# Weights laid out by tile, x loaded turned, and the sampled tokens' retention states updated inside the second FFN

## The chip, the cores and the metric

The program runs on all 8 cores of one Trainium2 chip, with no traffic between them. Each core has one of the 8 prompts (2048 tokens) and 16 of the 128 sampled tokens. The metric is the device time in microseconds of the slowest core. A core has TensorE (PE; PEld is its weight load), VectorE (DVE), ScalarE (ACT), GpSimd (POOL) and SyncE (SP). The first four compute; POOL and SP also issue the DMAs, POOL all those that turn float32 into bfloat16 on the way.

## The reference

One layer, for two groups of tokens with the same weights:

```
h <- LN1(alpha*h + 0.5*SwiGLU_1(h))
h <- LN2(alpha*h + W_o[ sig(ga)*(A(h) W_ao) + sig(gb)*(R(h) W_ro) ])
h <- LN3(alpha*h + 0.5*SwiGLU_2(h))

swiglu(x): gate, up = split(x @ w_up); return (silu(gate) * up) @ w_down      # 1024 -> 2*2816 -> 1024
A: grouped-query attention over a window of 128 (8 heads, 2 kv heads, 64 wide)
R: retention, 4 heads of 128x128; per head: S' = gamma*S + k^T v ; o = q S' ; then group norm and a swish gate
```

All of q, k, v of both mixers, the retention gate and both branch gates come out of one projection `w_in`. For the prompt R runs in chunks of 128 tokens that carry a state from one to the next. Each sampled token has its own state (4 x 128 x 128 float32, 256 KB), which is read, updated and written back, and its own key and value cache.

## The kernel before

A core's prompt is worked on in two halves (`blk` 0 and 1) of 8 tiles of 128 tokens; the 16 sampled tokens are a ninth tile (`SMP`) of the first half. Each half goes through three stages: `f1` (first FFN), `m` (mixers, gates, output projection) and `f2` (second FFN). Activations that feed matmuls lie turned in `hT` (features on partitions, tokens in columns).

An FFN's up part has 22 column blocks j of w_up, each for three groups of tiles: group 0 is tiles 0 and 1 (256 columns, 272 with the sampled tokens), groups 1 and 2 have 384 columns. One (j, group) is a *unit* (`up_unit`): 8 matmuls for the gate half, 8 for the up half, a silu on ACT (L825) and a product on DVE (L1093). `up_units` lists the units: the first four j for one group after the other, then all groups of each j. The down part (`down`, L419) is 44 matmuls of 512 columns a tile, followed by a layer norm on DVE with one step on POOL.

The up weights come in pairs of j, 2 MB of float32 as two DMAs with runs of 1 KB, into three buffers (`load_up`, L1319); `load_dn` (L1323) brings two rows of blocks of w_down, in runs of 4 KB. POOL issues both, one `load_dn` with each `load_up`, and `load_up` waits until the units of the pair three before are done. x comes by rows (`xb`, L1328); TensorE turns it (`tr_x`, L397) and ACT copies it to `hT`: at the start for the first half, between the down projections of `f2` for the second.

The mixers run over the tiles s = 0 to 7, with all engines' programs written out in order: scores (L476), the rotation of q and k on POOL (L1355 to L1365), softmax on ACT and DVE, the retention of the chunk. In the first half the sampled tokens ride along: `smp_slot(s)` does a step of their attention, and `SMP_AT` puts two or three of the 16 states in each s. For a state, SP loads it (`Sp`) and a row of values spread over 128 partitions (`vbc`), with three buffers each; POOL multiplies `vbc` with k (L1381), DVE makes gamma*S + kv (L1221), TensorE multiplies the new state with q in float32 (L600), ACT copies the result out, and SP stores the state, waits for the store to land and loads the state three on. The rotation tables (`rot`) come by SP too, in the same queue.

The gates come next (`chunk`, L658): for each group of tiles, eight column blocks f, with the weights in four pairs (`load_pair`: 3 MB of float32 in five DMAs, L1336 to L1341), then the output projection (`out_proj`, L673). In the first half the groups go in the order 1, 2, 0 (`b_order`), so that the sampled tokens come last. The first pair is issued by POOL after tile 5, the others later, each when its place in SBUF is free.

Of the kernel before, what the change touches and what calls it, by code (L numbers as in the profile page):

```python
# [6 lines left out]
F32 = mybir.dt.float32  # L7
# [5 lines left out]
NCORES = 8  # L13
# [4 lines left out]
NP2 = NJ // 2  # L18
NS = 16
# [93 lines left out]
def tiles_of(blk):  # L113
    return [SMP, 0, 1, 2, 3, 4, 5, 6, 7] if blk == 0 else [0, 1, 2, 3, 4, 5, 6, 7]


def groups_of(blk):

    return [(0, 272, [SMP, 0, 1]) if blk == 0 else (16, 256, [0, 1]), (272, 384, [2, 3, 4]), (656, 384, [5, 6, 7])]
# [6 lines left out]
def b_order(blk):  # L126
    return [1, 2, 0] if blk == 0 else [0, 1, 2]


def up_units(blk, which):  # L130

    gs = [0, 1, 2] if which == 0 else b_order(blk)
    return [(j, g) for g in gs for j in range(4)] + [(j, g) for j in range(4, NJ) for g in gs]


def last_unit(blk, which, jp):
    return max(i for i, (j, g) in enumerate(up_units(blk, which)) if j // 2 == jp)


def ln_list():  # L140
    out = []
    for blk in range(2):
        out += [(blk, "f1", t) for t in tiles_of(blk)]
        out += [(blk, "m", t) for g in b_order(blk) for t in groups_of(blk)[g][2]]
        out += [(blk, "f2", t) for t in tiles_of(blk)]
    return out
# [16 lines left out]
SMP_AT = {1: (0, 1), 2: (2, 3), 3: (4, 5), 4: (6, 7), 5: (8, 9, 10), 6: (11, 12, 13), 7: (14, 15)}  # L163


def emit(C):
# [9 lines left out]
    xs = din("xs", [NS, D])  # L176
    ck = din("ck", [NS, 128, 128])
    cv = din("cv", [NS, 128, 128])
    st_in = din("st", [NS, 4, 128, 128])
    relb = din("relb", [32, 8])  # L180
    w_in = din("w_in", [D, 4864])
    sinks = din("sinks", [8])
    w_ao = din("w_ao", [512, D])
    w_ro = din("w_ro", [512, D])
    w_o = din("w_o", [D, D])
    wup_d = [din("f1u", [D, 2 * DFF]), din("f2u", [D, 2 * DFF])]
    wdn_d = [din("f1d", [DFF, D]), din("f2d", [DFF, D])]
# [7 lines left out]
    sp_out = dout("sp", [4, 128, 128])  # L195
    kws = dout("kws", [NS, 128, 128])
    vws = dout("vws", [NS, 128, 128])
    ss_out = dout("ss", [NS, 4, 128, 128])
# [5 lines left out]
    with ExitStack() as es:  # L204
# [63 lines left out]
        smS = A.alloc([128, 8], F32, "smS")  # L268

# [5 lines left out]
        wup = [A.alloc([128, 8, 2, 256], BF16, "wup") for _ in range(3)]  # L275
# [8 lines left out]
        wkv = at(c0_ + 16384, [128, 8, 256], BF16, "wkv")  # L284
        R = Region(a0, b0)
        orT = R.alloc([128, 8, NCOL], BF16, "orT")
        Ssc = R.alloc([128, 8, 260], F32, "Ssc")
        Pm = R.alloc([128, 8, 264], BF16, "Pm")
        PT = R.alloc([128, 2, 2, 512], BF16, "PT")
# [4 lines left out]
        kaT = R.alloc([128, 16 + 9 * 128], BF16, "kaT")  # L294
        va = R.alloc([128, 9, 128], BF16, "va")
        qh = R.alloc([128, 4, 128], BF16, "qh")
# [7 lines left out]
        Sp = [R.alloc([128, 4, 128], F32, "Sp") for _ in range(3)]  # L304
        vbc = [R.alloc([128, 4, 128], F32, "vbc") for _ in range(3)]
        qsS = [R.alloc([128, 4, 128], F32, "qsS") for _ in range(2)]
        oP = R.alloc([128, 4, 2, 64], BF16, "oP")
        kvout = R.alloc([128, 256], F32, "kvout")
        kvb = R.alloc([128, 256], BF16, "kvb")
        qkT32 = R.alloc([128, 8, NS], F32, "qkT32")  # L310
# [3 lines left out]
        oTs = R.alloc([128, 4, NS], F32, "oTs")  # L314
        vr32 = at(s0, [128, 512], F32, "vr32")
        Wk, Wv, KT = [at(c0_ + 20480 + i * 4096, [128, NS, 128], BF16, n) for i, n in enumerate(("Wk", "Wv", "KT"))]

        wpr = [at(o, [128, 24, 256], BF16, "wpr") for o in (c0_ + 20480, c0_ + 8192, u0, a0 + 16640)]
        th = [[at(u0 + 12288 + (2 * i + k) * 1536, [128, 384], F32, "th") for k in range(2)] for i in range(2)]
        wo = at(b0, [128, 8, D], BF16, "wo")  # L320
        mT = [at(o, [128, 8, 384], BF16, "mT") for o in (u0 + 18432, b0 + 16384)]

        xb = [at(c0_ + i * 2048, [128, D], BF16, "xb") for i in range(9)]
        G = at(c0_ + 18432, [128, 8, 256], F32, "G")
        Lsb = at(c0_ + 18432 + 8192, [8, 512], F32, "Lsb")
        TTs = at(c0_ + 18432 + 8192 + 2048, [8, 128], F32, "TTs")
# [28 lines left out]
        def _(e):  # L355
# [35 lines left out]
            def tr_x(blk, i):  # L391
                t = tiles_of(blk)[i]
                P, col = place(t)
                e.wait_ge(*done("d_xb%d" % i, blk))
                b = half(take(("xtr", blk, i), ("xhT", blk, i)))
                for kc in range(8):
                    ins = e.transpose(out=b[:, kc * 128:kc * 128 + P], in_=xb[i][0:P, kc * 128:(kc + 1) * 128], identity=idb[0:P, 0:P])  # L397
                ins.then_inc(*mark("xtr", blk, i))

            def up_unit(blk, which, u):  # L400
                j, g = up_units(blk, which)[u]
                col, n, tl = groups_of(blk)[g]
                e.wait_ge(*done("d_wup%d" % (j // 2 % 3), blk, which, j // 2))
                for hf in range(2):
                    b = take(("up", blk, which, u, hf), ("silu" if hf == 0 else "act", blk, which, u))
                    for kc in range(8):
                        ins = e.matmul(ps[:, b, 0:n], lhsT=wup[j // 2 % 3][:, kc, hf, j % 2 * 128:j % 2 * 128 + 128],  # L407
                                       rhs=hT[:, kc, col:col + n], start=(kc == 0), stop=(kc == 7))
                    ins.then_inc(*mark("up", blk, which, u, hf))
# [1241 lines left out]

_CACHE = {}


# [35 lines left out]
```

## Time and profile before

| | before |
|---|---|
| time, median of 3 runs | 1667.47 us (1667.05 to 1900.33) |
| profiled execution | 1667.02 us, span of its slowest core 1665.5 us |
| TensorE busy | 1491.0 us, 90% of the span |
| VectorE, ScalarE, GpSimd busy | 671.0, 450.8, 484.0 us |
| DMA queue of POOL | 164288 packets, 102.81 MB, 47.9% of 16 engines |
| DMA queue of SP | 40080 packets, 75.16 MB, 15.2% |
| first half: start and up 1, down 1, mixers and gates, up 2, down 2 | 0 to 204, to 292, to 657, to 827, to 917 us |
| second half: the same | to 1070, to 1149, to 1412, to 1580, to 1656 us |

A busy TensorE is one that has a matmul in flight, and its clock is granted in two levels, 1.2 and 2.4 GHz; in the stage table PEclk is the granted share, 1.00 for the full clock all the time. GB/s of the POOL queue count what is written, that is half of the float32 bytes that are read. The first half has the sampled tokens in all three stages, the second has none, so the two halves can be compared stage by stage.

### The profile page before, as it was taken

How to read it: one execution, taken by the hardware profiler on the slowest of the kernel's cores; microseconds unless marked ns; L12 is line 12 of the kernel's file. 1: busy time of each engine (PE TensorE's matmuls, PEld its weight loads, DVE VectorE, ACT ScalarE, POOL GpSimd, SP SyncE). 2: the span in 40 equal slices, each digit the busy share in tenths (PEclk: the TensorE clock that was granted, in tenths of full speed). 3: DMA queues.
4: the chain of work that ended last, by engine and by line, in shares of the span. 5: the costliest groups of instructions: out<-in, count | busy, mean ns of one | idle time of the engine just before them, and what ended most of it. 6: DMA issues, size and time to landing. Idle time of an engine off the chain costs nothing.

```text
span 1665.5 us, 28308 instructions; the slowest of 8 cores (1648.9 to 1665.5 us)
## 1 busy us (share of the span) xinstructions
PE 1491.0 (90%) x9842; PEld 900.1 (54%) x9842; DVE 671.0 (40%) x1240; ACT 450.8 (27%) x957; POOL 484.0 (29%) x508
## 2 busy tenths in 40 slices
PE   3899999887647898899999999999987899799997
PEld 2566644545434464566644666545555555466643
DVE  0122155466543355222155322255787345322255
ACT  1211212455432232311100111112777232311100
POOL 2112031565543233122111114012667323212011
PEclk8999999988668999999999999999999999999999
DMA  9599397314486425799373798953008716798422
GB/s 137 71 178 123 55 142 198 108 29 106 98 143 100 70 83 106 145 156 146 58 135 110 135 132 114 124 143 127 9 9 107 106 64 127 146 133 116 63 77 89
DMA packets 204504, 179.78 MB, mean 108 GB/s; under 512 B 27528, under 2 KB 172840, under 8 KB 204336
## 3 DMA queue, kind: packets, MB, share of 16 engines
q0 software_dynamic: 164288, 102.81, 47.9%
q1 hardware_dynamic: 40080, 75.16, 15.2%
q8 instruction: 85, 1.39, 0.3%
q14 instruction: 51, 0.42, 0.1%
HBM read 250.71 MB, written 32.10 MB: 170 GB/s over the span
## 4 chain that ended last, share of the span: by engine, by line
PE 77%; DMA 6%; POOL 5%; DVE 5%; issue 4%; ACT 2%; SPq 0%; POOLq 0%; DVEq 0%; ACTq 0%
PE ps L407 37%; PE ps L419 19%; PE ps L658 8%; PE ps L442 4%; PE ps L673 3%; DMA ss<-Sp 2%; DMA wup<-f1u 2%; PE ps L432 1%; DMA vbc<-vscr 1%; POOL qs L1359 1%; PE ps L388 1%; DMA wpr<-w_ro 1%; DMA rot<-consts 1%; DVE hx L1073 1%; POOL tB L1356 1%
## 5 line engine op out<-in xcount | busy, mean ns | idle before, releaser
L407 PE MATMUL ps<-hT,wup 128*128 128x384 bf16 (+2 forms) x4224 | 627.2, 312 | 36.2 <-DMA wup<-f1u 19.2
L407 PEld LDWEIGHTS ps<-hT,wup 128*128 128x128 bf16 x4224 | 415.9, 99 | 246.0 <-issue 43.7
L1093 DVE TENSOR_TENSOR actT<-sg,ps 128x384 bf16<-128x384 f32 (+2 forms) x264 | 134.9, 513 | 517.1 <-PE ps L407 509.9
L419 PE MATMUL ps<-wdn,actT 128*128 128x512 bf16 (+1 forms) x1496 | 326.8, 379 | 3.8 <-DVE actT L1093 3.8
L825 ACT ACTIVATE sg<-ps 128x384 f32<-128x384 f32 (+2 forms) x264 | 120.7, 459 | 513.4 <-PE ps L407 508.1
L419 PEld LDWEIGHTS ps<-wdn,actT 128*128 128x128 bf16 (+1 forms) x1496 | 144.6, 97 | 177.4 <-issue 6.0
L1395 POOL TENSOR_TENSOR mvL<-mvL,cst 128x1 f32<-128x1 f32 (+1 forms) x51 | 73.5, 1441 | 405.7 <-DVE mvL L1082 405.7
L1073 DVE SCALAR_TENSOR_TENSOR hx<-ps,hx 128x1024 f32<-128x1024 f32 (+1 forms) x51 | 62.4, 1223 | 196.4 <-PE ps L419 129.5
L658 PE MATMUL ps<-hT,wpr 128*128 128x384 bf16 (+2 forms) x768 | 131.4, 315 | 6.2 <-DMA wpr<-w_ro 5.8
L1319 POOL DMA_DIRECT2D wup<-f1u x44 | 39.3, 907 | 256.0 <-PE ps L407 256.0
L658 PEld LDWEIGHTS ps<-hT,wpr 128*128 128x128 bf16 x768 | 75.5, 100 | 45.5 <-issue 9.1
L1319 POOL DMA_DIRECT2D wup<-f2u x44 | 39.3, 898 | 189.8 <-PE ps L407 188.3
L957 ACT ACTIVATE th<-ps 128x384 f32<-128x384 f32 (+2 forms) x96 | 43.7, 459 | 148.7 <-PE ps L658 147.3
L806 ACT CAST hb<-hx 128x1024 bf16<-128x1024 f32 (+1 forms) x34 | 35.5, 1045 | 172.4 <-DVE hx L1086 172.4
L1244 DVE SCALAR_TENSOR_TENSOR th<-th,ps 128x384 f32<-128x384 f32 (+2 forms) x96 | 46.5, 510 | 82.7 <-PE ps L658 60.7
L1086 DVE SCALAR_TENSOR_TENSOR hx<-hx,mvL,lb 128x1024 f32<-128x1024 f32 (+1 forms) x51 | 65.5, 1284 | 31.1 <-POOL mvL L1395 31.1
L673 PE MATMUL ps<-wo,mT 128*128 128x512 bf16 (+1 forms) x272 | 66.5, 402 | 12.7 <-POOL mT L1390 10.2
L851 ACT ACTIVATE Pm<-Ssc,nm 128x257 bf16<-128x257 f32 (+1 forms) x128 | 63.2, 502 | 45.7 <-DVE nm L1129 45.7
L658 PE MATMUL ps<-orT,wpr 128*128 128x384 bf16 (+2 forms) x384 | 72.9, 313 | 1.8 <-DVE oP L1139 1.8
L1390 POOL TENSOR_TENSOR mT<-th,th 128x384 bf16<-128x384 f32 (+2 forms) x48 | 43.8, 917 | 92.7 <-DVE th L1244 92.7
L1077 DVE BATCH_NORM_STATS2 stL<-hx 128x6 f32<-128x512 f32 (+1 forms) x102 | 65.6, 684 | 5.3
L1083 DVE SCALAR_TENSOR_TENSOR hx<-hx,mvL,lg 128x1024 f32<-128x1024 f32 (+1 forms) x51 | 65.0, 1275 | 0.0
(165 smaller groups left out, 1396.9 us busy)
## 6 DMA issues: line engine op xcount, KB each, us to landing
wup<-f1u POOLq DMA_DIRECT2D x44, 512.0 KB, 11.7
wup<-f2u POOLq DMA_DIRECT2D x44, 512.0 KB, 10.8
h<-hx SPq DMA_DIRECT2D x32, 512.0 KB, 3.0
hx<-h SPq DMA_DIRECT2D x32, 512.0 KB, 3.6
wdn<-f1d POOLq DMA_DIRECT2D x22, 512.0 KB, 14.4
wdn<-f2d POOLq DMA_DIRECT2D x22, 512.0 KB, 13.3
hx<-xp SPq DMA_DIRECT2D x16, 512.0 KB, 4.6
wpr<-w_in POOLq DMA_DIRECT2D x16, 512.0 KB, 8.9
```

The source lines that it names most:

```text
L407: ins = e.matmul(ps[:, b, 0:n], lhsT=wup[j // 2 % 3][:, kc, hf, j % 2 * 128:j % 2 * 128 + 128], rhs=hT[:, kc, col:col + n], start=(kc == 0 ...
L419: ins = e.matmul(ps[0:P, b + dh, :], lhsT=actT[:, j, col:col + P], rhs=wdn[:, j, dh * 512:(dh + 1) * 512], start=(j == 0), stop=(j == NJ - 1))
L442: ins = e.matmul(ps[0:P, b, 0:n], lhsT=hT[:, kc, col:col + P], rhs=wt[:, kc, lo:lo + n], start=(kc == 0), stop=(kc == 7))
L658: ins = e.matmul(ps[:, b, 0:n], lhsT=w[:, base + kc, o:o + 128], rhs=src[:, kc, col:col + n], start=(kc == 0), stop=(kc == cnt - 1))
L673: ins = e.matmul(ps[0:P, b + dh, :], lhsT=mT[gi % 2][:, f, off:off + P], rhs=wo[:, f, dh * 512:(dh + 1) * 512], start=(f == 0), stop=(f == 7))
L825: e.activation(out=sg[u % 2][:, 0:n], in_=ps[:, C.bank.get(("up", blk, which, u, 0), 0), 0:n], func=AF.Silu).then_inc(*mark("silu", blk, w ...
L1073: e.scalar_tensor_tensor(out=h, in0=bank2(C.bank.get(("ln", n), 0), P), scalar=LNC, in1=h, op0=ALU.mult, op1=ALU.add).then_inc(*mark("ln_r ...
L1077: e.bn_stats(out=sl[0:P, a, :], in_=hx[n % 3][0:P, a * 512:(a + 1) * 512]).then_inc(*mark("dve"))
L1086: e.scalar_tensor_tensor(out=h, in0=h, scalar=mv[0:P, 3:4], in1=lb_t[0:P], op0=ALU.mult, op1=ALU.add).then_inc(*mark("ln_h", n))
L1093: e.tensor_tensor(out=actT[:, j, col:col + n], in0=sg[u % 2][:, 0:n], in1=ps[:, C.bank.get(("up", blk, which, u, 1), 0), 0:n], op=ALU.mult ...
L1319: e.dma_start(out=wup[jp % 3][:, :, hf, :], in_=wu_v[:, :, hf, jp, :]).then_inc(*landed("d_wup%d" % (jp % 3), blk, which, jp))
L1395: e.tensor_tensor(out=mv[0:P, 3:4], in0=mv[0:P, 2:3], in1=mhalf[0:P], op=ALU.pow).then_inc(*mark("ln_pow", n))
```

## The change

The host hands the arrays over in another layout, and the program is rearranged around that.

- **Weights by tile.** Each block j of w_up is one array of 128 partitions x 2048 values, as the buffer wants it; `load_up` is one DMA a j into one of six buffers (`NW`, the same bytes as three pairs), and the second FFN begins with buffer 3 (`slot_of`). w_down, the parts of w_in, the gates' weights (one DMA a pair instead of five) and w_o are laid out likewise. `up_units` now begins with three j a group.
- **x turned.** `xt` holds x in the layout of `hT`; `load_x` is one DMA a group, straight into `hT`. `tr_x` and the copies are gone. The key cache is also handed over turned, so that `smp_tr_k` and its copies are gone.
- **When weights are asked for.** `load_dn` now goes with the single j from 6 to 16. The first three up blocks of `f2` are issued after the gates' third pair, and the fourth pair before the gates begin.
- **The states in the second FFN.** `SMP_AT` now maps a unit to a state: after unit 9 + 3x of the first half's `f2` comes the update of state x on DVE, after the next unit its matmuls on TensorE (`smp_unit`); four buffers. POOL makes the state's product behind the weight loads of a j. SP loads and stores states behind the stage's layer norms.
- **The sampled tokens' gates in the second half.** `tiles_of` has `SMP` in `f1` of the first half, and in `m` and `f2` of the second. Their gathered outputs wait in `orTs` and are copied to `orT` in the second half. The groups go in the order 0, 1, 2 in both halves.

The first place is the start, on POOL, whose queue brings x (`xb`, and `hT` now) and the up weights (`wup`). Before:

```order
L1328 DMA xb_143<-xs 16x1024
L1328 DMA xb_144<-xp 128x1024
L1328 DMA xb_145<-xp 128x1024
L1319 DMA wup_79<-f1u 128x8x256 x2
L1328 DMA xb_146<-xp 128x1024
L1328 DMA xb_147<-xp 128x1024
L1328 DMA xb_148<-xp 128x1024
L1319 DMA wup_80<-f1u 128x8x256 x2
```

Of the change, the same queue:

```order
L1308 DMA hT_43<-xt 128x8x272
L1301 DMA wup_83<-f1u 128x2048
L1301 DMA wup_84<-f1u 128x2048
L1308 DMA hT_43<-xt 128x8x384
L1301 DMA wup_85<-f1u 128x2048
L1308 DMA hT_43<-xt 128x8x384
L1301 DMA wup_86<-f1u 128x2048
```

Half a pair now stands behind each part of x, and the third group's x behind three blocks instead of two pairs.

The second place is TensorE in the mixers of the first half, before, where two states (`Sp`) stand between the gate projection of one tile and the scores (L476) of the next:

```order
L442 MATMUL ps<-wkr_85,hT_43 128x512 x8
L544 MATMUL ps<-idb_55,oP_120 128x128 x4
L546 MATMUL ps<-idb_55,rg_111 128x128 x4
L570 MATMUL ps<-qaT_97,KT_131 128x4 x32
L600 MATMUL ps<-qkT_81_123,Sp_112 128x1 x4
L600 MATMUL ps<-qkT_81_123,Sp_113 128x1 x4
L432 MATMUL ps<-hT_43,wqa_88 128x384 x16
L476 MATMUL ps<-kaT_98,qaT_97 128x256 x8
```

Of the change, TensorE in the up part of the second FFN of the first half:

```order
L421 MATMUL ps<-hT_43,wup_83 128x256 x16
L421 MATMUL ps<-hT_43,wup_83 128x384 x16
L617 MATMUL ps<-qkT_35_77,Sp_141 128x1 x4
L421 MATMUL ps<-hT_43,wup_83 128x384 x16
L421 MATMUL ps<-hT_43,wup_84 128x256 x16
L421 MATMUL ps<-hT_43,wup_84 128x384 x16
L617 MATMUL ps<-qkT_35_77,Sp_142 128x1 x4
L421 MATMUL ps<-hT_43,wup_84 128x384 x16
```

A state's matmuls have moved to a place behind the second unit of each j, one state a j.

The third place is POOL's queue in that same stage, of the change, with its waits; before, it held only weight loads there (and those of the second half's x):

```order
L1301 DMA wup_86<-f2u 128x2048 [waits mT,d_kvo,up]
L1304 DMA wdn_82<-f2d 128x2048
L1301 DMA wup_87<-f2u 128x2048 [waits up]
L1304 DMA wdn_82<-f2d 128x2048
L1354 TENSOR_TENSOR vbc_145<-vbc_145,qkT_35_77 128x512 [waits d_vbc0,d_Sp0]
L1301 DMA wup_88<-f2u 128x2048 [waits up]
L1304 DMA wdn_82<-f2d 128x2048
L1354 TENSOR_TENSOR vbc_146<-vbc_146,qkT_35_77 128x512 [waits d_vbc1,d_Sp1]
```

A state's product stands between the weight loads of two blocks, and each down load now goes with one block j. The core of the diff:

```
+NW = 6
...
-def tiles_of(blk):
-    return [SMP, 0, 1, 2, 3, 4, 5, 6, 7] if blk == 0 else [0, 1, 2, 3, 4, 5, 6, 7]
...
+def tiles_of(blk, st):
+
+    return [SMP] * ((blk, st) in ((0, "f1"), (1, "m"), (1, "f2"))) + [0, 1, 2, 3, 4, 5, 6, 7]
...
-SMP_AT = {1: (0, 1), 2: (2, 3), 3: (4, 5), 4: (6, 7), 5: (8, 9, 10), 6: (11, 12, 13), 7: (14, 15)}
+SMP_AT = {9 + 3 * x: x for x in range(NS)}
+SMP_END = 60
...
+            def smp_unit(u):
+                if u - 1 in SMP_AT:
+                    x = SMP_AT[u - 1]
+                    e.wait_ge(*done("s_Sn", x))
+                    b = take(("s_so", x), ("s_oT", x))
+                    for h in range(4):
+                        ins = e.matmul(ps[:, b, h:h + 1], lhsT=Sp[x % 4][:, h, :], rhs=qkT32[:, h, x:x + 1], start=True, stop=True)
+                    ins.then_inc(*mark("s_so", x))
...
+            def load_up(blk, which, j):
+                if j >= NW:
+                    e.wait_ge(*done("up", blk, which, last_unit(blk, which, j - NW), 1))
+                k = slot_of(which, j)
+                e.dma_start(out=wup[k][:].rearrange("p a b c -> p (a b c)"), in_=wup_d[which][j]).then_inc(*landed("d_wup%d" % k, blk, which, j))
...
+            def load_x(blk, g):
+                col, n, tl = groups_of(blk, "f1")[g]
+                e.dma_start(out=hT[:, :, col:col + n], in_=xt[blk][g].rearrange("p (a b) -> p a b", a=8)).then_inc(*landed("d_x%d" % g, blk))
...
+                e.dma_start(out=wpr[p][:].rearrange("p a b -> p (a b)"), in_=wpr_d[p]).then_inc(*landed("d_wpr%d" % p, blk))
...
+                for j in range(NW, NJ + NW):
+                    if j < NJ:
+                        load_up(blk, 1, j)
+                    if j - NW < NP2:
+                        load_dn(blk, 1, j - NW)
+                    if blk == 0 and 1 <= j - NW <= NS:
+                        smp_kv(j - NW - 1)
...
+                    for x in range(4):
+                        smp_load(x)
+                    for x in range(NS):
+                        smp_store(x)
```

## Rows read from the trace of the kernel before

**Rows 1.** The head of the page, its span and the spread of the cores:

```profile
span 1665.5 us, 28308 instructions; the slowest of 8 cores (1648.9 to 1665.5 us)
```

**Rows 2.** Stage table: start:end and length, busy of PE, PEld, DVE, ACT, POOL, PEclk, DMA share, GB/s:

```profile
292.00:657.00 365.00, 283.13 (x2036) 175.00 (x2035) 181.54 (x405) 139.13 (x331) 161.49 (x163) 0.85 0.47 93
657.00:827.00 170.00, 162.53 (x1103) 106.53 (x1100) 46.51 (x82) 37.79 (x74) 32.70 (x41) 0.99 0.87 128
827.00:917.00 90.00, 89.85 (x467) 42.59 (x468) 43.18 (x57) 8.10 (x8) 16.57 (x14) 1.00 0.53 118
917.00:1070.00 153.00, 152.28 (x1052) 102.59 (x1049) 38.32 (x73) 30.09 (x66) 32.10 (x38) 1.00 0.92 128
...
1149.00:1412.00 263.00, 232.41 (x1782) 143.99 (x1779) 160.33 (x316) 129.79 (x296) 133.16 (x136) 0.96 0.41 74
1412.00:1580.00 168.00, 157.20 (x1083) 105.26 (x1084) 42.96 (x80) 37.33 (x74) 26.57 (x31) 0.98 0.74 118
```

**Rows 3.** Timeline of the first 64 us, PE: start, length, line, what [idle before]:

```profile
37.88 5.27 PE L407 MATMUL ps<-hT,wup 128*128 128x272 bf16 x32 [13.18 <-DMA wup<-f1u]
```

**Rows 4.** The chain that ended last: start, length, what:

```profile
62.87 137.52 PE ps L407 x928
...
916.46 152.84 PE ps L407 x1056
...
1579.57 76.15 PE ps L419 x352
```

**Rows 5.** Windows inside the first FFN's weight loads, columns as in rows 2:

```profile
168.00:170.00 2.00, 2.00 (x14) 1.22 (x13) 0.32 (x1) 0.49 (x1) 0.00 (x0) 1.00 1.27 154
...
176.00:178.00 2.00, 2.00 (x14) 1.22 (x13) 0.55 (x1) 0.00 (x0) 0.00 (x0) 1.00 1.10 200
```

**Rows 6.** The last three wdn loads of the first FFN, issued together, and their landing:

```profile
L1323 POOL DMA_DIRECT2D wdn<-f1d x3: 726/748/756, 160.4 to 161.8; - x3
...
DMA to landing us min/median/max: 14.8/16.8/18.5
```

**Rows 7.** Timeline of PE: scores of the first and the last tile of each half:

```profile
318.28 0.40 PE L476 MATMUL ps<-kaT,qaT 64*128 64x128 bf16 x8
...
464.06 0.61 PE L476 MATMUL ps<-kaT,qaT 64*128 64x256 bf16 x4 [1.01 <-DVE oP L1139]
...
1163.93 0.61 PE L476 MATMUL ps<-kaT,qaT 64*128 64x256 bf16 x8
...
1262.79 0.39 PE L476 MATMUL ps<-kaT,qaT 64*128 64x256 bf16 x4 [0.66 <-DVE vsc L1182]
```

**Rows 8.** Waits from 292 to 657 us: who, on whom, total us, times, longest:

```profile
DVE Sp L1221 <- POOL vbc L1381: 44.2, 9, 8.2
...
POOL vbc L1381 <- DMA vbc<-vscr: 36.5, 8, 8.0
```

**Rows 9.** Timeline of PE: state matmuls at the full clock and at the low one:

```profile
460.10 2.96 PE L600 MATMUL ps<-qkT,Sp 128*128 128x1 f32 x24
...
509.23 1.83 PE L600 MATMUL ps<-qkT,Sp 128*128 128x1 f32 x8 [5.08 <-DVE Sp L1221]
```

**Rows 10.** Timeline of PE: gates of the second half, weights of the fourth pair:

```profile
1307.86 1.86 PE L658 MATMUL ps<-hT,wpr 128*128 128x256 bf16 x8 [5.76 <-DMA wpr<-w_ro]
```

**Rows 11.** Groups on POOL from 1250 to 1300 us: gate weights, four pairs:

```profile
L1338 POOL DMA_DIRECT2D wpr<-w_ao x8 | 5.0, 643 | 0.0
L1336 POOL DMA_DIRECT2D wpr<-w_in x4 | 3.9, 981 | 0.0
...
L1340 POOL DMA_DIRECT2D wpr<-w_in x4 | 3.7, 934 | 0.0
```

**Rows 12.** The state products on DVE: ns min/median/max:

```profile
L1221 DVE SCALAR_TENSOR_TENSOR Sp<-Sp,vbc x64: 276/286/1351, 348.1 to 508.6; 128x128 f32<-128x128 f32 x64
```

**Rows 13.** DMA issues from 330 to 510 us: count, KB each, median us to landing:

```profile
ss<-Sp SPq DMA_DIRECT2D x16, 256.0 KB, 5.8
...
vbc<-vscr SPq DMA_DIRECT2D x13, 256.0 KB, 5.8
```

More of the change, by code:

```diff
@@ L274, in emit @@
         u0 = A.top
-        wup = [A.alloc([128, 8, 2, 256], BF16, "wup") for _ in range(3)]
+        wup = [A.alloc([128, 8, 2, 128], BF16, "wup") for _ in range(NW)]
         c0_ = A.top
@@ L389, in tr_hT @@
                 ins.then_inc(*mark("tr", n))
[L391 to L398, printed above, removed]
             def up_unit(blk, which, u):
                 j, g = up_units(blk, which)[u]
-                col, n, tl = groups_of(blk)[g]
-                e.wait_ge(*done("d_wup%d" % (j // 2 % 3), blk, which, j // 2))
+                col, n, tl = groups_of(blk, FF[which])[g]
+                w = wup[slot_of(which, j)]
+                e.wait_ge(*done("d_wup%d" % slot_of(which, j), blk, which, j))
                 for hf in range(2):
@@ L555, in smp_tr_qk @@
                 ins.then_inc(*mark("s_qktr"))
[L557 to L563 removed]
             def smp_scores():
[L566 removed]
+                e.wait_ge(*done("s_kT"))
                 b = [take(("s_sc", g), ("s_e", g), SEVEN) for g in range(2)]
@@ L771, in _ @@
                             tr_hT(late.pop(0))
-                        if f == 0 and gi == 2 and late:
+                        if f == 0 and g == 2 and late:
                             tr_hT(late.pop(0))
-                for t in groups_of(blk)[order[2]][2]:
+                for t in groups_of(blk, "m")[2][2]:
                     out_proj(blk, t)
@@ L1035, in _ @@
                             ev_hT(late.pop(0))
-                        if f == 0 and gi == 2 and late:
+                        if f == 0 and g == 2 and late:
                             ev_hT(late.pop(0))
@@ L1055, in _ @@
                     silu(blk, 1, u)
-                if blk == 0:
-                    for i in range(8):
-                        ev_x(1, i)
+                    if blk == 0:
+                        smp_unit(u)
         @block.vector
@@ L1313, in _ @@
         def _(e):
-            def load_up(blk, which, jp):
-                wu_v = wup_d[which].rearrange("(kc p) (two j c) -> p kc two j c", p=128, two=2, c=256)
-                if jp >= 3:
-                    e.wait_ge(*done("up", blk, which, last_unit(blk, which, jp - 3), 1))
-                for hf in range(2):
-                    e.dma_start(out=wup[jp % 3][:, :, hf, :], in_=wu_v[:, :, hf, jp, :]).then_inc(*landed("d_wup%d" % (jp % 3), blk, which, jp))
-            def load_dn(blk, which, q):
-                wd_v = wdn_d[which].rearrange("(j p) c -> p j c", p=128)
-                e.dma_start(out=wdn[:, 2 * q:2 * q + 2, :], in_=wd_v[:, 2 * q:2 * q + 2, :]).then_inc(*landed("d_wdn", blk, which, q))
@@ L1500, in _ @@
-                load_up(blk, 1, 2)
-                inv_ln(last[-1])
-                for jp in range(NP2):
-                    load_dn(blk, 1, jp)
-                    if jp + 3 < NP2:
-                        load_up(blk, 1, jp + 3)
-                    if blk == 0 and 2 <= jp < 6:
-                        load_x(1, 2 * jp - 4)
-                        load_x(1, 2 * jp - 3)
+                        if g == 0 and f == 3:
+                            e.wait_ge(*done("orT", blk, 7))
+                            e.dma_start(out=wo[:].rearrange("p a b -> p (a b)"), in_=wo_d).then_inc(*landed("d_wo", blk))
@@ L1514, in _ @@
+                    for j in range(3, NW):
+                        load_up(1, 0, j)
+                for t in tiles_of(blk, "f2"):
                     inv_ln(LN_AT[(blk, "f2", t)])
@@ L1639, in _ @@
             for i in range(3):
+                e.wait_ge(sem("d_st%d" % i), C.total["d_st%d" % i])
+            for i in range(4):
                 e.wait_ge(sem("d_ss%d" % i), C.total["d_ss%d" % i])
-                e.wait_ge(sem("d_st%d" % i), C.total["d_st%d" % i])
     return nc
```

530 lines of the change are left out of this document (253 added, 277 removed).

## The prediction

> **What bounds the kernel now.** I read the stage table first. The span is 1665.5 us [rows 1]; cutting it at the stages [rows 2] shows TensorE busy for 89.85 of 90 us in a down projection and 152.28 of 153 in the first FFN of the second half, but only 283.13 of 365 in the mixers and gates of the first half, at a granted clock of 0.85, against 232.41 of 263 at 0.96 for the same stretch of the second half. The reader is to see two kinds of stage: FFN stages that are TensorE's own work, which nothing but less work shortens, and three slow stretches (the start, and the two mixer stretches) where it waits. The timeline and the chain then show the start: the second pair of up weights is waited for until 37.88 [rows 3], and the last 928 matmuls of the first FFN's up part begin only at 62.87 [rows 4]. The chain gives the pace of the FFNs too: 1056 matmuls in 152.84 us, so 6.95 us for one of 22 column blocks (j), and 352 down matmuls of 512 columns in 76.15 us, so 0.216 us each and 9.52 for a tile of 44.
>
> **The change, part by part.** I go through the span in stages and add the differences.
>
> *Start.* Today x comes by rows and is turned on TensorE; now it lands turned, and the program may start on a group once its x and one 1 MB block of weights are there. All of x (1040 columns x 8 x 128 values of 2 bytes, 2.13 MB) and three blocks (0.524 MB each as bf16) must land before the unit (j 0, group 2). While 1 KB rows of up weights flowed, the DMA moved 154 GB/s as written in a 2 us slice, and 200 in one where the 4 KB rows of the down weights flowed [rows 5]; x keeps rows of 1.1 to 1.5 KB, so I take 140 for it (somewhat below the row, which is one of the better slices), and 185 for the weights, whose rows grow to 8 KB. That is 15.2 + 8.5 us; the two tables that SP loads meanwhile (1.3 MB by their shapes) take some 4.4, and I allow 3.5 us from the span's start to the first bytes; both are my estimates, and they move the end by a few us only. Group 2 can then start near 32. What is left then is 960 matmuls; scaled by their columns (20912 against 20256) from the row of 928 in 137.52 us [rows 4] they take 142 us, so the up part ends at 174 instead of 200.4 (62.87 + 137.52): **-26**. With 130 GB/s for everything it is -22, with 200 it is -32.
>
> *Mixers and gates, first half.* The first scores of the half start at 318.28, 26 us after the stage begins, and at 1163.93, 15 us after it, in the second half; the last scores follow 145.8 and 98.9 us later [rows 7]. So of the 102 us by which the stretch is longer, 11 lie ahead of the first scores (the sampled tokens' projections, which stay), 47 between the scores, and 44 behind them. What fills the 91 is the state update that the change takes out of here: VectorE waited 44.2 us for GpSimd's products, which waited 36.5 for the broadcast values by DMA [rows 8], and TensorE's 128 state matmuls stood behind that, the last of them after 5.08 us of idling at the low clock [rows 9]. The attention of the sampled tokens and their gate projection stay; I keep 10 of the 91 for them. Then the weights of the gates: in the second half, where no state is in the way, the last pair is still waited for, 5.76 us [rows 10]. Each pair took five issues on GpSimd, 12.6 us for four pairs even without the smallest part [rows 11], and that queue also holds the rotations that TensorE waits for. Now it is one issue a pair, at most 0.98 each. I take 4 of the wait and 6 of the issue time, **-10**. So 365 becomes 263 + 11 + 10 - 10 = 274, **-91**. If all of the 91 goes and the other terms hold, -101; if half of it stays, -56.
>
> *Second FFN, first half.* The up part loses the 16 columns of the sampled tokens, and 168 us [rows 2] is its length without them; it gains the states. Each is 8 recorded matmuls: 24 took 2.96 us at the full clock and 8 took 1.83 at the low one [rows 9]. In a dense stage the full clock holds (1.00 in the FFN rows), so 16 x 0.99 = 16 us, and 2 more for the transposes of their outputs. 168 + 18 = 186 against 170, **+16**; with the low clock everywhere +29. The other engines' share lies under TensorE: four VectorE products of 0.286 us a state [rows 12] fall within the unit that follows (384 of 1024 columns of 6.95 us, 2.6 us). What could wait: VectorE holds the next gate product until GpSimd has made the state's product, GpSimd holds the next weight load until the state has landed, and SP, which reloads a buffer, waits for its store to land. SP's round is a store (5.8 us to landing [rows 13]) and, as an estimate, 1 us for its issues, so about 7 us against 7.9 us between states (6.95 + 0.99), and the load (vbc, 5.8 to landing) has four buffers of lead. I cost the ring at nothing; if that cover is gone, the rival below prices it.
>
> *Down, first half.* Eight tiles instead of nine, and no x transposes between them: 76.2 against 89.5, **-13**.
>
> *Second half.* Mixers and gates: the same -10 for the gate weights, plus one output projection of 16 matmuls (3.5 us) and 16 more columns in 192 matmuls (1.3): **-5**. Up part of the second FFN, 16 columns more in 352 matmuls: **+2.4**. Down, one tile more: **+9.5**. The first FFN of this half keeps its length: it is already at TensorE's pace.
>
> The sum is -26 - 91 + 16 - 13 - 5 + 2.4 + 9.5 = -107 us. The profiled execution took 1667.02 us, 1.5 more than its span and 0.4 below the median of the runs (1667.47). 1667 - 107 = **1560 us**.
>
> **One rate that could be the bound.** The down weights used to come with every pair of blocks through the FFN; now they are all issued in the 11 blocks from 6 to 16, so 3.15 MB are read per 6.95 us there, 453 GB/s. Three loads of 1.05 MB with 4 KB rows, issued 0.73 us apart, landed after 14.8, 16.8 and 18.5 us [rows 6], so 2.6 us apart ((18.5 - 14.8) / 2 + 0.73), which is 406 GB/s: 7.8 us a block, 0.8 us late on each of 11, 9 us in all, with five blocks of weights loaded ahead (35 us, or 39 with states). So no wait. The Trainium skill (DMA: Bandwidth & Descriptors, Specifications) states a limit of about 358 GB/s for one core when both cores of a memory stack stream; by that, as an estimate, a block takes 8.8 us and the lag is 20 us, still inside the lead, and in the FFN with the states (0.79 MB more, every 7.9 us) it is 34 us, just at the lead, so that the sum would be 0 to 5 us higher. The trace's 406 was reached with all eight cores running, so here I go by the row.
>
> **The rivals.**
> *The FFNs become DMA-bound.* For it: the burst above, and the 128 GB/s at a DMA share of 0.92 in the FFN of the second half [rows 2], which is near full with less traffic. Against: that was with 1 KB rows. If 8 KB rows move no faster than 150 GB/s as written (300 read), a block takes 10.5 us, the lag reaches 39 us, and about 9 us of it pass the lead less one landing (30 us), in three FFNs; in the one with states 13.1 against 7.9 gives about 23. That is 1560 + 50 = 1610. Chance 0.11.
> *The state ring sets the pace of the second FFN.* If stores land in 10 us under the weights' traffic, SP's round is 11.5, it falls 3.6 us behind per state, 43 over twelve, and some 13 of that are covered: 1590. Chance 0.12.
> *The mixers keep half.* The first half's waits may be those of the sampled attention, whose chain crosses four engines: 45 instead of 10 stay, 1595. For it: the waits on the rotations' table and on GpSimd are not all by states. Against: the two largest waits are. Chance 0.13.
> *The start gains little*, since the turned x has short rows: 10 instead of 26, 1576. Chance 0.09.
> *Slower than before.* The ring again, with a dearer round: to lose 107 us, 16 states must each hold TensorE for 6.7 us, so that the round takes 14.6 us from one state to the next. Rows show landings under 6 us in the median, so a store would have to land in 13. Chance 0.02.
> My forecast, none of these: 0.53.
>
> **How the numbers follow.** The forecast's own range is 1536 to 1580, from the ends of start (-32 to -22) and mixers (-101 to -80), and +16 to +29 for the states. The range over all cases adds the ring, the mixers and the start, and leaves out half of the DMA rival: 1530 to 1602. A measurement here tells 2% from no change, so faster means under 1634: all cases but the last and the tail of the first, 0.95; within 2%: 0.035; slower: 0.015.
>
> **What would show it.** Start: the (j 0, group 2) unit at 28 to 36, and the end of the up part near 174. Mixers: last scores of the first half 100 to 112 us after the first, no wait on wpr above 2 us. Second FFN: 186 us, 128 state matmuls at about 0.12 us each, VectorE's waits on the states' products under 5 us in sum. I am wrong if TensorE waits for wup inside an FFN (DMA rival), if VectorE's state products are waited for there (ring), or if the first half's mixers stay above 300 us.

## The result, and the profile after

The changed kernel takes 1619.33 us (median of 3) against 1667.47: a ratio of 0.971, with an interval of 0.967 to 0.975. I had forecast 1560 with a range of 1530 to 1602, so the sign held and the size did not: about 48 of the 107 us came. (Some executions of every kernel are disturbed and take longer; all ratios leave these out, and single times below are those of profiled executions.)

The page of the profile after: span, TensorE, and the two DMA queues.

```profile
span 1617.0 us, 27871 instructions; the slowest of 8 cores (1599.6 to 1617.0 us)
...
PE 1473.8 (91%) x9690; PEld 887.1 (55%) x9690; DVE 668.3 (41%) x1241; ACT 433.2 (27%) x939; POOL 397.0 (25%) x451
...
q0 software_dynamic: 28704, 102.80, 39.2%
q1 hardware_dynamic: 27376, 75.16, 14.7%
```

The span fell by 48.5 us (1665.5 to 1617.0), TensorE's busy time only from 1491.0 to 1473.8. Both queues carry the bytes they did, the POOL queue in 28704 packets instead of 164288, 39.2% of the engines' time instead of 47.9.

To compare stages I cut both profiles at the first matmul of each stage (core 5 before, core 0 after, the slowest of each; for the up part this is a few us later than the cut of [rows 2], so the lengths differ a little from those). Columns as in [rows 2]. Before, the four stages on which the readings below rest (start, mixers and second FFN up of the first half, gates of the second):

```profile
0.00:203.80 203.80, 171.19 (x1141) 112.26 (x1142) 35.22 (x69) 41.97 (x82) 32.48 (x46) 0.96 0.84 115
...
293.60:510.90 217.30, 152.11 (x1194) 96.85 (x1195) 115.86 (x282) 96.57 (x255) 116.80 (x117) 0.79 0.48 98
...
661.70:827.10 165.40, 158.35 (x1072) 104.53 (x1072) 42.46 (x78) 35.90 (x73) 31.52 (x40) 0.99 0.85 126
...
1275.70:1412.80 137.10, 122.46 (x824) 75.83 (x821) 64.31 (x117) 42.92 (x83) 47.21 (x49) 0.98 0.58 102
```

After:

```profile
0.00:186.50 186.50, 163.59 (x1069) 106.58 (x1070) 35.22 (x69) 33.90 (x73) 20.54 (x40) 0.98 0.75 125
...
276.50:414.50 138.00, 120.53 (x1050) 74.23 (x1051) 94.23 (x209) 88.48 (x225) 87.93 (x88) 0.93 0.23 57
414.50:557.20 142.70, 125.86 (x833) 77.19 (x831) 66.02 (x121) 43.48 (x84) 39.46 (x42) 0.95 0.52 106
557.20:768.80 211.60, 182.95 (x1211) 123.44 (x1209) 58.04 (x153) 40.62 (x94) 37.53 (x48) 0.93 0.69 145
...
1206.00:1350.50 144.50, 130.22 (x845) 78.34 (x846) 67.82 (x116) 41.37 (x74) 40.16 (x42) 0.95 0.49 108
1350.50:1519.50 169.00, 159.97 (x1074) 105.02 (x1074) 42.55 (x78) 36.58 (x73) 17.27 (x29) 0.98 0.57 104
```

| stage | before | after | difference | forecast |
|---|---|---|---|---|
| start, first FFN up | 203.8 | 186.5 | -17.3 | -26 |
| mixers, first half | 217.3 | 138.0 | -79.3 | -91 with the gates |
| gates, first half | 150.8 | 142.7 | -8.1 | |
| **second FFN up, first half** | 165.4 | 211.6 | **+46.2** | +16 |
| down, first half's second FFN | 89.2 | 76.0 | -13.2 | -13 |
| mixers, second half | 126.5 | 127.1 | +0.6 | -5 with the gates |
| **gates, second half** | 137.1 | 144.5 | **+7.4** | |
| second FFN up, second half | 166.8 | 169.0 | +2.2 | +2.4 |
| last down | 76.1 | 85.7 | +9.6 | +9.5 |

The stages not in the table moved by 0.0 to 1.2 us, the time behind the last matmul by 2.0. The largest differences hold on all eight cores, with one size to be read with care: the mixers of the first half took 203 to 217 us by core before and 135.5 to 138.1 after, 75 less in the mean of the cores where the slowest ones show 79. So three terms missed: the stage that took the states in by 30, the mixers and gates of the second half by about 13, the start by 9. What TensorE waited for in the whole span names a suspect for each. Three of the waits of TensorE, after (who, on whom, total us, times, longest):

```profile
PE ps L617 <- DVE Sp L1201: 19.2, 6, 5.7
PE ps L659 <- DMA wpr<-wpr: 14.7, 2, 7.9
PE ps L421 <- DMA hT<-xt: 9.3, 1, 9.3
```

The first is the states' product, not there when TensorE comes to it; the second the gates' weights, once in each half; the third x of the second group.

**The states, up close.** SP's own queue shows its round. SyncE, after: start, length, line, what:

```profile
606.04 0.41 SPq L1529 DMA_DIRECT2D ss<-Sp  x1
623.60 0.33 SPq L1524 DMA_DIRECT2D Sp<-st  x1
623.98 0.67 SPq L1525 DMA_DIRECT2D vbc<-vscr  x1
624.75 0.43 SPq L1529 DMA_DIRECT2D ss<-Sp  x1
```

L1529 stores state 1 at 606.04; the load of state 5 into the same buffer (L1524, and its values, L1525) goes out at 623.60, when the store has landed, and only then comes the store of state 2. From 606.04 to 735.41 SP gets from the store of state 1 to that of state 12, 11.8 us from one to the next, while TensorE could take one every 7.75. On TensorE, states 4 and 5 (start, length, line, what, [idle before]):

```profile
627.25 0.95 PE L617 MATMUL ps<-qkT,Sp 128*128 128x1 f32 x8
628.06 7.11 PE L421 MATMUL ps<-hT,wup 128*128 128x384 bf16 x48
639.96 1.35 PE L617 MATMUL ps<-qkT,Sp 128*128 128x1 f32 x8 [4.79 <-DVE Sp L1201]
641.17 8.44 PE L421 MATMUL ps<-hT,wup 128*128 128x384 bf16 x48
```

State 5 is waited for 4.79 us, and the weights' matmuls behind it take 8.44 us instead of 7.11: after such an idle time part of them runs at the lower of the two clock levels. The granted clock (the first of the last three columns) shows it, before and behind this wait:

```profile
628.00:635.00 7.00, 7.00 (x50) 4.65 (x49) 1.05 (x3) 1.53 (x4) 0.00 (x0) 1.00 1.02 195
640.00:643.00 3.00, 3.00 (x14) 2.03 (x15) 0.17 (x1) 0.17 (x1) 0.00 (x0) 0.58 1.10 199
```

The six waits are 19.2 us. Of the six blocks of 48 matmuls behind them, five took 8.4 to 8.9 us, together 7.8 us more than five times 7.11, and the states' own matmuls took some 2 us more. That is 29 of the 30 us by which the stage exceeds the forecast (165.4 + 16 = 181.4).

And the engines' load in that stretch (596 to 632 us): packets, MB and share of 16 engines' time by queue, then issues with their count, KB and median us to landing:

```profile
q0 software_dynamic: 1385, 5.03, 88.7%
q1 hardware_dynamic: 729, 1.33, 14.0%
...
Sp<-st SPq DMA_DIRECT2D x2, 256.0 KB, 9.4
vbc<-vscr SPq DMA_DIRECT2D x2, 256.0 KB, 14.0
ss<-Sp SPq DMA_DIRECT2D x2, 256.0 KB, 16.7
```

The two queues together hold the 16 engines for all of the time (88.7 + 14.0%), and the two stores of this stretch landed after 16.7 us in the median (9.1 for all 16 of the stage), where [rows 13] had 5.8 in the mixers.

### The profile page after: what moved, and what is told of

Its sections match the earlier page's. It is cut to its first block, busy times and chain, and to the rows that moved or that the text cites. A ratio compares the mean times of both kernels' runs of the same rounds, so it can differ in the third digit from the quotient of the medians.

```text
span 1617.0 us, 27871 instructions; the slowest of 8 cores (1599.6 to 1617.0 us)
## 1 busy us (share of the span) xinstructions
PE 1473.8 (91%) x9690; PEld 887.1 (55%) x9690; DVE 668.3 (41%) x1241; ACT 433.2 (27%) x939; POOL 397.0 (25%) x451
## 3 DMA queue, kind: packets, MB, share of 16 engines
q0 software_dynamic: 28704, 102.80, 39.2%
## 4 chain that ended last, share of the span: by engine, by line
PE 71%; DMA 13%; POOL 5%; DVE 5%; issue 4%; ACT 1%; SPq 1%; POOLq 0%; DVEq 0%; ACTq 0%
PE ps L421 32%; PE ps L432 20%; PE ps L659 8%; DMA ss<-Sp 7%; PE ps L455 4%; DMA wpr<-wpr 4%; PE ps L673 3%; DMA hT<-xt 2%; POOL qs L1332 1%; DVE mx L1103 1%; POOL mvL L1367 1%; DVE stL L1053 1%; DVE hx L1049 1%; PE ps L410 1%; PE ps L445 1%
## 5 line engine op out<-in xcount | busy, mean ns | idle before, releaser
L421 PE MATMUL ps<-hT,wup 128*128 128x384 bf16 (+2 forms) x4224 | 639.3, 315 | 31.5 <-DMA hT<-xt 9.3
L1301 POOL DMA_DIRECT2D wup<-f1u x44 | 23.5, 537 | 212.1 <-PE ps L421 212.1
L1301 POOL DMA_DIRECT2D wup<-f2u x44 | 24.7, 563 | 145.6 <-PE ps L421 145.2
```

Of the source, the lines that this page charges most:

```text
L421: ins = e.matmul(ps[:, b, 0:n], lhsT=w[:, kc, hf, :], rhs=hT[:, kc, col:col + n], start=(kc == 0), stop=(kc == 7))
```

## The experiments

The theories. **A:** SP's round sets the pace of the states, since it waits for each store before it does anything else. **B:** the engines are full, because the down weights now come in 11 blocks in a row, and no order helps. **C:** the gates' fourth pair is late because three up blocks stand ahead of it in POOL's queue. Its rival **D:** it waits for the pairs ahead, or the up blocks, asked for later, are then late themselves. And for the start: bytes that share the engines, or x's short rows and the order.

**e1_lag.** SP waits for the store before its last.

```
                 e.dma_start(out=ss_out[x], ...)
-                if x + 4 < NS:
-                    e.wait_ge(*done("d_ss%d" % (x % 4), x))
-                    e.wait_ge(*done("s_so", x))
-                    smp_load(x + 4)
+                if x > 0 and x + 3 < NS:
+                    e.wait_ge(*done("d_ss%d" % ((x - 1) % 4), x - 1))
+                    e.wait_ge(*done("s_so", x - 1))
+                    smp_load(x + 3)
```

> SP no longer waits for the store it has just issued: it waits for the one before, then loads the state three on, with the same four buffers. Theory A (the round on SP, store, landing, load, one state at a time, 10.2 us against 7.9 between states, sets the pace): the up part of the second FFN of the first half falls from 212 us to 180 to 188, TensorE waits under 3 us for the state products (19 now), and the time falls by 22 to 30 us to 1590 to 1597. Theory B (the DMA engines are full while the down weights come in 11 blocks: a block asks for 1.83 MB as written in 7.9 us, 232 GB/s, and the full engines wrote 178): the waits stay, the stage stays at 200 or more, the time at 1610 or more.

Measured: 1605.55 us in the profiled execution, ratio 0.9615 (0.9598 to 0.9633); the stage takes 196 to 199 us on the eight cores. Its wait on the states, and the stage in three windows (columns as in [rows 2]):

```profile
PE ps L617 <- DVE Sp L1201: 8.6, 4, 3.4
```

```profile
596.00:632.00 36.00, 36.00 (x262) 25.77 (x261) 11.19 (x30) 7.00 (x18) 7.65 (x11) 1.00 1.03 178
632.00:690.00 58.00, 49.37 (x302) 32.17 (x301) 13.22 (x40) 8.32 (x22) 12.70 (x17) 0.88 1.01 204
690.00:745.00 55.00, 55.00 (x393) 38.57 (x392) 17.21 (x51) 11.78 (x30) 6.98 (x8) 1.00 0.39 98
```

Between the two forecasts: more than half of the waits are gone, those left lie where the engines are full (DMA share 1.03 and 1.01, PEclk 0.88 in the second window); from 690 us on, where no down weights come and the share is 0.39, TensorE is busy all the time. So A is a cause and not the only one.

**e2_spread.** The down weights with every second block, as before the change.

```
-                    if j - NW < NP2:
-                        load_dn(blk, 1, j - NW)
+                    if (j - NW) % 2 == 0:
+                        load_dn(blk, 1, (j - NW) // 2)
```

> In the second FFN the down weights are asked for with every second block again, as before the change, in both halves; SP's order stays. Theory A (SP's one-at-a-time round): a store lands sooner when less flows (7 instead of 9 us), so the round is 8.2 to 8.5 us, still above 7.9: waits for state products of 5 to 12 us remain, the stage takes 190 to 200. Theory B (full engines alone): the waits are gone, the stage takes 180 to 185.

Measured (one run): 1611.64 us; the stage takes 189.4 to 198.3 us on six cores, about as A had it, and 203.3 and 207.4 on the other two. TensorE waits for states on every core, for 4.3 to 19.0 us, so B alone is out. The slowest core, in the windows used above:

```profile
596.00:632.00 36.00, 36.00 (x264) 25.97 (x261) 12.15 (x35) 7.00 (x18) 8.25 (x11) 1.00 1.04 177
632.00:690.00 58.00, 47.74 (x312) 32.44 (x312) 12.83 (x37) 8.32 (x22) 11.04 (x15) 0.91 0.73 142
690.00:745.00 55.00, 46.27 (x314) 32.03 (x313) 12.76 (x37) 8.57 (x23) 7.55 (x11) 0.94 0.79 156
```

From 632 us on the engines are not full (0.73 and 0.79), and there the waits lie: that is SP's round without full engines. But the landings did not shorten as A had it: the stores' median is 7.9 to 9.8 us by core, 7.6 to 9.1 in the changed kernel. A store that lands after 9.2 us (this core) and about 1 us of issues still make a round above 7.75.

**e7_lag_spread.** Both.

> Both edits of the second FFN: SP waits for the store before its last, and the down weights come with every second block. Alone they took the stage from 202 to 212 us (by core) to 196 and 197 to 207. If both causes are there (SP's one-at-a-time round, and engines full in the burst), the stage now takes 180 to 186 us, with under 3 us of waits for state products, and the time is 1588 to 1597. If a third cause remains, it stays at 191 or more.

Measured: 1591.74 us, ratio 0.9542 (0.9521 to 0.9562); the stage takes 181.0 to 182.1 us on the eight cores, and TensorE's waits on states are gone on six of them, 0.3 and 0.9 us on the other two. The windows of the slowest core, and its stores' landings over the stage:

```profile
596.00:632.00 36.00, 36.00 (x261) 25.78 (x260) 10.97 (x33) 7.27 (x19) 7.65 (x10) 1.00 1.04 188
632.00:690.00 58.00, 58.00 (x421) 41.53 (x419) 18.77 (x55) 11.60 (x30) 15.24 (x20) 1.00 1.02 216
```

```profile
ss<-Sp SPq DMA_DIRECT2D x16, 256.0 KB, 10.0
```

Here the reader should see what did not change: the engines are as full (1.04 and 1.02), and a store lands no sooner (10.0 us). But SP no longer stands behind the landing, and the engines now just keep up. Why just, as an estimate: in the FFN without states, in the burst (880 to 940 us after the change), the POOL queue alone held the engines and wrote 9.93 MB in 60 us, 166 GB/s, or 331 as read:

```profile
q0 software_dynamic: 2728, 9.93, 100.0%
```

In the stretch with states the SP queue moved 1.33 MB in 14.0% of 36 us, 264 GB/s of engine time. So a block of the burst needs 1.05 MB / 166 + 0.786 MB / 264 = 6.3 + 3.0 = 9.3 us of all engines, and TensorE asks for one every 7.75; with half a down load a block it is 4.7 + 3.0 = 7.7. The SP queue's rate differs by window, 216 to 275 GB/s in the first two windows of the change, e1, e2 and this run, so the sums are 9.2 to 10.0 and 7.6 to 8.4. Above 181 us the stage has an excess of 18 to 31 us by core after the change, 8 to 26 with the down loads spread (e2), 15 to 18 with SP's order changed (e1). In the mean of the cores it takes 204 to 206 us after the change, 197 with either edit alone and 181 with both: each alone is worth 7 to 9 us, both together 22 to 24. Take away both causes, and the excess is gone.

**e3_four.** The first four states only; the others are left out.

> Only the first four states are updated (the other twelve are left out, and stand-ins fill their outputs), so SP loads each buffer once. By both theories the four states cost what TensorE spends on them: the stage takes 165.5 + 4 x 0.8 + 1 for the transposes, 168 to 172 us; the whole time 1574 to 1580. If something else in the stage costs (silu, gate products, the transposes at the end), it takes over 176.

Measured (one run): 1579.82 us; the stage takes 171.1 to 172.1 us on the eight cores, as both theories had it. From there to the 181.0 to 182.1 of the run before, twelve more states add some 10 us, 0.8 each: the price of a state that is there in time. Four states at 0.8 on top of the 165.4 before leave 2.5 to 3.5 us, of which the forecast had 2 for the transposes; nothing larger is hidden in the stage.

**e4_pair.** The fourth pair ahead of the three up blocks.

```
-                        for j in range(3):
-                            load_up(blk, 1, j)
                         e.wait_ge(*done("exp", blk, 7, 1))
                         e.wait_ge(sem("rot"), C.total["rot"])
                         load_pair(3, blk)
+                        for j in range(3):
+                            load_up(blk, 1, j)
```

> The gates' fourth pair of weights is issued ahead of the three up blocks of the second FFN. Theory C (the pair's 3 MB wait behind the blocks' 3 MB in the same queue): it lands after 17 to 20 us instead of 30, the waits of 7.9 and 6.8 us go, with 1 to 2 us of low clock behind each, the gates take 133 and 136 us instead of 142.6 and 144.5, the time falls by 14 to 18 us to 1601 to 1606. Rival D (the pair waits for the two pairs ahead of it, or the up blocks, now late, are waited for at the start of the FFN): the time falls by less than 5 us.

Measured: ratio 0.9669 (0.9632 to 0.9707), an interval that overlaps that of the changed kernel, 1611.86 us; gates 139.2 to 140.7 us in the first half and 141.8 to 143.8 in the second, on the eight cores. The pair's wait is gone as C had it, and the gain is not there, for a reason that neither had. TensorE of this run, in the second half:

```profile
1246.10 6.52 PE L673 MATMUL ps<-wo,mT 128*16 128x512 bf16 x16 [5.40 <-DMA wo<-wo]
```

The wait has passed to the output projection's weights (wo), which now stand behind the up blocks, 5.40 us here and 5.21 in the first half, and the matmuls behind it took 6.52 us instead of 3.62, at a granted clock of 0.54.

**e9_order.** The up blocks behind wo.

```
-                        for j in range(3):
-                            load_up(blk, 1, j)
...
                             e.dma_start(out=wo[:]..., in_=wo_d)...
+                            for j in range(3):
+                                load_up(blk, 1, j)
```

> The three up blocks of the second FFN are issued behind the load of the output projection's weights (wo), so that neither the fourth pair nor wo waits behind them (with the pair alone moved ahead, the wait passed to wo: 5.4 us twice). Expected: no wait on wpr or wo above 2 us, gates 132 to 136 and 135 to 138 us instead of 142.6 and 144.5, the time 1600 to 1608. If the blocks are then late, TensorE waits for wup at the start of the second FFN, and the up part grows by what the gates lose.

Measured: ratio 0.9579 (0.9542 to 0.9615), 1598.98 us; gates 130.4 to 133.3 us in the first half and 132.3 to 134.9 in the second, on the eight cores, no wait on either in TensorE's list, and none on up blocks at the start of the FFN that comes next. So C holds, for both loads: it was the order in the queue. In each half it is worth some 10 us (means of the eight cores: 141.5 to 131.4, and 143.4 to 133.2). The slowest core's gates:

```profile
412.40:544.80 132.40, 123.28 (x831) 75.98 (x829) 66.02 (x121) 43.53 (x84) 39.41 (x42) 0.99 0.53 113
1196.90:1330.70 133.80, 126.31 (x844) 77.13 (x844) 67.78 (x117) 41.37 (x74) 40.16 (x42) 0.99 0.52 116
```

**e6_g.** The table after the 20th unit.

```
-            e.dma_start(out=G[:], ...scr...)
             e.wait_ge(*done("up", 0, 0, 20, 1))
+            e.dma_start(out=G[:], ...scr...)
```

> The changed kernel, with SP's 1 MB bias table loaded after the 20th unit instead of at 12 us. If the start is bound by bytes (the table shares the engines with x), the second group's units start at 21 to 26 us instead of 30.1, and the up part ends at 178 to 182 instead of 186.5. If x's 1.1 to 1.5 KB rows or the order in the queue bind, the start stays at 29 or later.

Measured (one run): 1607.91 us; the up part ends at 177.3 to 180.5 us on the eight cores, 184.9 to 189.5 without the edit. TensorE's first units after the change, and in this run:

```profile
30.13 20.12 PE L421 MATMUL ps<-hT,wup 128*128 128x384 bf16 x122 [9.32 <-DMA hT<-xt]
```

```profile
24.07 26.17 PE L421 MATMUL ps<-hT,wup 128*128 128x384 bf16 x173 [2.41 <-DMA hT<-xt]
```

The 9.32 us of idling become 2.41, and the units behind them run 173 matmuls in 26.17 us (0.151 each) instead of 122 in 20.12 (0.165), at a granted clock of 1.00 up to 50 us instead of 0.93, behind a wait of 2.41 us instead of 9.32. So the table's bytes, which shared the engines with x, set this part of the start, and x's rows and the order alone are out for it; the wait on the first block of weights (9.1 and 10.4 us on these cores) is there in both kernels.

**e5_before_one.** The kernel before, with one state in the mixers; fifteen are left out.

> The kernel before, with one state updated in the mixers instead of 16 (the other fifteen are left out, a stand-in fills their outputs); the rest of the sampled tokens' work stays where it was. If the states alone made the first half's mixers long, these fall from 217 us to 138 to 145 (138 after the change), and the gates from 151 to 141 to 146; the whole time to 1578 to 1590. If the change's other parts there (the key cache handed over turned, the weights by tile) gave 20 us or more of it, the mixers stay at 158 or above.

Measured (one run): 1604.18 us, above the 1578 to 1590 expected; mixers 146.6 to 148.4 us on the eight cores, between the two cases, gates 146.6 to 152.1. The mixers of the slowest core:

```profile
295.30:443.70 148.40, 124.78 (x1075) 75.61 (x1076) 98.92 (x219) 93.11 (x240) 96.08 (x97) 0.92 0.30 59
```

So fifteen states were 69 of the 79 us that the mixers lost on the slowest cores, 63 of 75 in the mean of all cores. The other 10 to 12, and the 8 of the gates, come from the rest of the change (what of it, was not separated), or from the one state that stayed.

**e10_all.** The four edits of e1, e2, e6 and e9 on the changed kernel, and **e0_after**, the changed kernel on the same chip.

> The four edits together on the changed kernel: SP waits for the store before its last, down weights with every second block of the second FFN, up blocks behind wo, the bias table after the 20th unit. If their gains add: up part of the first FFN ends at 178, gates 131 and 133, up part with the states 181 to 183, so 1617 - 8 - 12 - 11 - 28 = 1558 us of span, 1555 to 1566 by core and run, ratio to before 0.935. If the edits get in each other's way on the queues (the states meet the up blocks that are now issued later), the stage with the states grows to 190 or more and the time stays above 1568.

> The changed kernel as it is, beside the runs of the same chip: 1610 to 1622 us, the up part with the states 200 to 212 us by core.

Measured: e0_after 1617.3 us, ratio 0.970 (0.9654 to 0.9746), with 199.4 to 212.2 us by core for the stage with the states. e10_all 1560.18 us, ratio 0.9367 (0.9342 to 0.9392): the gains add. Its page, and the stage table of its slowest core at the four stages that the edits touch (columns as in [rows 2]):

```profile
span 1558.6 us, 27871 instructions; the slowest of 8 cores (1550.6 to 1558.6 us)
```

```profile
0.00:182.70 182.70, 165.35 (x1068) 107.32 (x1068) 35.21 (x69) 33.91 (x73) 20.45 (x40) 0.98 0.78 128
...
408.40:538.80 130.40, 121.55 (x831) 75.48 (x829) 65.52 (x116) 42.89 (x82) 39.42 (x42) 1.00 0.54 116
538.80:719.70 180.90, 171.50 (x1211) 119.44 (x1209) 57.60 (x153) 40.62 (x94) 37.77 (x48) 0.98 0.79 170
...
1158.20:1290.70 132.50, 124.95 (x845) 76.47 (x846) 67.84 (x116) 41.35 (x74) 40.17 (x42) 1.00 0.55 117
```

The stage with the states is 180.9 us long (PEclk 0.98 against 0.93), the gates take 130.4 and 132.5; the up part at the start ends at 177.0 to 182.7 by core.

## Why the prediction was wrong, point by point

- **The step that failed first: "I cost the ring at nothing".** SP's round was put at 7 us from landings of 5.8 [rows 13], which are those of the mixers, where the engines were 47% busy [rows 2]. The stage that the states moved to has a share of 0.69, and 1.03 in the burst; over the stage stores landed after 9.1 us in the median, and the round was 11.8. The sign that the prediction named for it came too: VectorE's waits on the states' products were to stay "under 5 us in sum", and after the change they are:

```profile
DVE Sp L1201 <- POOL vbc L1354: 24.7, 6, 6.6
```

  The mechanism stood among the rivals, with its price: "If stores land in 10 us ... 1590", which is 30 us on this stage. It came, with 30 us, and I had given it 0.12. That the price fits is in part luck: it was worked out from SP's round alone, and e1 and e2 show that the round and the full engines share the loss.
- **"So no wait" for the burst of down loads** was right for TensorE's wait on weights (past the first block at the start there is none), and wrong in what it left out. The sum of weights and states was made only for the lag of the weights, at a rate that the forecast then set aside, and in the rival at 300 GB/s; the forecast went by 406 GB/s read, from three loads that landed close together [rows 6], and by landings of 5.8 us for the states. That the same bytes would hold up SP's stores was asked in the ring's rival alone. The rate over 60 us is 331 GB/s read, and both loads together need about 9.3 us of engine time a block, an estimate worked out above. The Trainium skill (DMA: Bandwidth & Descriptors, Specifications) states some 358 GB/s for a core when both cores of a stack stream; the 331 here lie below that, and I had set the rule aside for the row of a moment. The same page (Queues, rings and completion order) says that each DMA engine takes turns, a packet at a time, between the queues that have work. The rows agree as far as they go (both queues' shares add up to 102.7%, and SP's stores land after 16.7 us there instead of 5.8); the turns themselves no trace here shows.
- **"-10" for the gates' weights** took the issue time and a part of one wait. It did not ask what stands ahead of the fourth pair now: three up blocks, 1.57 MB as written. The pair landed after 30.5 us in the second half:

```profile
1207.96 1.71 POOL L1301 DMA_DIRECT2D wup<-f2u  x3
1209.63 0.56 POOL L1314 DMA_DIRECT2D wpr<-wpr  x1
```

```profile
1240.39 1.97 PE L659 MATMUL ps<-hT,wpr 128*128 128x272 bf16 x8 [6.83 <-DMA wpr<-wpr]
```

  L1301 issues the three blocks at 1207.96, L1314 the pair behind them, and TensorE idles 6.83 us (7.9 in the first half, against 5.76 in the second half before, [rows 10]). With the blocks behind wo the gates of the second half take 133.2 us in the mean of the cores, 5 below before: near the -5 of the forecast.
- **Start, "-26".** The queues had moved 4.46 MB by 32 us, where the forecast needed all of x, three blocks and the tables, 5.0 MB: near in bytes, and wrong in order. At 30.13 us TensorE had done 32 matmuls and not 96, because x of the second group landed only then, with the 1 MB table in flight beside it (it lands at 33.0 us). The (j 0, group 2) unit started at 41.1 us, not at 32, with 960 matmuls left. The table had been allowed 4.4 us with its partner, as an estimate "by a few us only"; without it the part ended 8 us sooner.
- **Mixers and gates of the first half, "-91"**: -87.4, and the main reason was right: 69 of it are fifteen of the states (e5), and the scores now run over 103 us (299.65 to 402.91), as forecast (100 to 112). The parts fit less well than the sum: the forecast had 81 us for the states and 10 for the gates' weights. Some 10 of what the mixers lost, on the slowest cores, were not separated, and the gates got 8 us shorter with a new wait of 7.9 us in them. That the sum still came so near is luck.
- **Price of the states on TensorE, "+16"**: 181.0 to 182.1 against 165.4 where nothing is late, so +16 held, with 0.8 us a state instead of 0.99. The two down parts (-13.2, +9.6) and the second half's up part (+2.2) came as worked out. No FFN without states waited for weights, though its burst filled the engines (100.0% above).

With the four costs taken out, the kernel runs at 1560 us, the number of the forecast; that shows the sum's terms to be attainable, not that the forecast was good: it was made for the change as it stood, whose order of queues was in the diff.

## What to carry to other kernels

When work moves to another stage, take its transfers at the load of the stage that it moves to: add up what all queues ask of the DMA engines per period (here some 9.3 us against 7.75), and ask what each queue does while it waits. Do not let a queue that loads ahead wait for the store that it has just issued; waiting for the store one older took no further buffer here. And for each load that moves, read what stands ahead of it in its queue, then what comes behind: when the pair was freed, the wait passed to wo.

## What the runs showed of the hardware that was not expected

Full engines and late landings are not by themselves a loss: e7's engines are full from 596 to 690 us (1.04 and 1.02), and its stores land no sooner, yet TensorE loses nothing. Nor are free engines by themselves a cure: with SP's old order e2 still waits where their share is 0.73 and 0.79. A wait of 1.8 to 5.7 us in a dense stage was followed by 1.3 to 1.75 us more on the next 48 matmuls, at the low clock, so that 19.2 us of waits became 29 us of stage; a wait of 0.48 us cost nothing on the 48. And the engines' time per byte differs by queue: 166 GB/s as written (331 as read) for weights that POOL's queue turns from float32 into bfloat16, 216 to 275 for the states on SP's; what makes the difference, no run separates.
